# A product-key expert layer: for two of nine tiles the second expert table is streamed once instead of gathered

## The chip, the cores and the metric

One Trainium2 chip, one of its cores. The metric is the device time of one execution in microseconds (us), the median of several.

## The reference

One decoder layer over 1024 prompt tokens and 64 sample tokens (8 sequences of 8), model width 1024, everything float32. Before the part that matters here stand a projection, a pooling mixer, an attention with forget gates, and a gated merge, which gives `h`. The last part is the expert layer: every token picks 8 x 16 = 128 of 16384 experts, by the best 16 of 128 keys on either half, and then the best 16 of the 256 sums.

```python
def peer_chunk(xc, w_query, sub_keys, peer_u, peer_v):
    q = (xc @ w_query).reshape(C, PEER_HEADS, 2, D_KEY_HALF)
    s = jnp.einsum('chpd,hpnd->chpn', q, sub_keys)
    s1, i1 = lax.top_k(s[:, :, 0], PEER_TOPK)
    s2, i2 = lax.top_k(s[:, :, 1], PEER_TOPK)
    cand_s = (s1[..., :, None] + s2[..., None, :]).reshape(C, PEER_HEADS, PEER_TOPK * PEER_TOPK)
    cand_i = (i1[..., :, None] * N_KEYS + i2[..., None, :]).reshape(C, PEER_HEADS, PEER_TOPK * PEER_TOPK)
    top_s, top_pos = lax.top_k(cand_s, PEER_TOPK)
    idx = jnp.take_along_axis(cand_i, top_pos, axis=-1)
    g = jax.nn.softmax(top_s, axis=-1)
    u = peer_u[idx]                                   # peer_u, peer_v: 16384 x 1024
    a = jax.nn.gelu(jnp.einsum('cd,chkd->chk', xc, u), approximate=False)
    v = peer_v[idx]
    return jnp.einsum('chk,chkd->cd', g * a, v)

# y = h + peer_ffn(rmsnorm(h))
```

## The kernel before

Tokens are taken in nine tiles: eight of 128 prompt tokens and tile 4 of the 64 sample tokens, whose picks lie two to a row. Three groups of tiles, [0, 1], [2, 3, 4] and [5, 6, 7, 8], go through projection, mixers, merge and queries. The picks of all tiles are one sequence of 1088 (128 a tile, 64 for tile 4): for a pick GpSimd gathers one row of 4 KB per token from the first table and, six picks later, one from the second, into rings of eight buffers each. VectorE multiplies and sums the first with the token's row (`dot`), ScalarE applies gelu, and the row of the second is added with its weight either by TensorE, with a diagonal matrix that ScalarE makes of the weights, or by VectorE (`weigh`); a plan made from assumed costs decides which (`ON_DVE`). The mixer stages of the next group, and the choice of experts of the next tile, are spread as slots over this sequence (`spread`): those of group 2 run beside the picks of tiles 2 to 4, and tiles 6 to 8 have only the choices of tiles 7 and 8 beside them. Each engine runs its part of this one order.

Of the kernel before, what the change touches and what calls it, by code (L numbers as in the profile page):

```python
# [22 lines left out]
def build(nc, x_prompt, x_sample, cache_k, cache_v, cache_logf, state_pool, page_table, norm_mix_g, w_in,  # L23
# [136 lines left out]


# [8 lines left out]
    assert NUNIT % RINGW == 0  # L170
    GMM = []
# [235 lines left out]

    def cost(stage, args):

        g = args[0] if args else LASTG  # L410
# [87 lines left out]
    ON_DVE, owed = [], 0.0  # L498
    for m in range(NPK):
        n, k = m + LAG, m - START[tile_of(m)]  # L500
        span = range(max(0, n - 8), n + 9)
        pe, dve = sum(pe_work[x] for x in span) / len(span), sum(dve_work[x] for x in span) / len(span)
        owed += max(0.0, min(1.0, (pe + 2.05 - dve - 1.35) / (2.05 + 1.3)))
        pick = k < 4 or (k > 4 and owed >= 0.5)
        owed -= pick
        ON_DVE.append(pick)
    CPE, CDV = [0], [0]
    for n in range(NPK):
        CPE.append(CPE[-1] + (not ON_DVE[n]))
        CDV.append(CDV[-1] + ON_DVE[n])  # L510


    with ExitStack() as top:
# [17 lines left out]
        iota16 = sb("iota16", [P, TOPK])  # L531
# [28 lines left out]
        cand_rest = sb("cand_rest", [P, TOPK * TOPK])  # L560
        eq = sb("eq", [P, 2, TOPK, TOPK])
        i16 = sb("i16", [P, 2, TOPK], U32)
# [11 lines left out]
        NI = 3  # L574
# [14 lines left out]
        R0 = sb("R0", [P, 4096])  # L589
        R1 = sb("R1", [P, 4096])  # L590
        R2 = sb("R2", [P, 2048])
        R3 = sb("R3", [P, 2080])
        R4 = sb("R4", [P, 2112])
        RW = sb("RW", [P, 8192])
# [80 lines left out]
        def w_rows(x):  # L675
# [8 lines left out]

        pb = top.enter_context(nc.psum_tensor("pb", [P, 6, 512], F32))
# [3 lines left out]
        c_sel, c_rcnt, c_i2, c_hr, c_mem, c_one, gain_in, ones_out, sk_in, skT_d, skT_c = (  # L689
            sem(x) for x in ("c_sel", "c_rcnt", "c_i2", "c_hr", "c_mem", "c_one", "gain_in", "ones_out", "sk_in", "skT_d", "skT_c"))  # L690
# [6 lines left out]
        von_d, q1_in = sem("von_d"), sem("q1_in")  # L697
# [12 lines left out]
        st_d, ex_d, pv_d, o_c, l_in, l_d, lb_d, o_s = (  # L710
            sem(x) for x in ("st_d", "ex_d", "pv_d", "o_c", "l_in", "l_d", "lb_d", "o_s"))
# [24 lines left out]

        def run_slot(stages, slot):
# [12 lines left out]
        with nc.Block() as block:  # L750
            @block.gpsimd
            def _(pool):
                pool.memset(ident[:], 0.0).then_inc(c_mem, 1)
                pool.memset(identb[:], 0.0).then_inc(c_mem, 1)
                pool.memset(causal[:], 0.0).then_inc(c_mem, 1)
                pool.memset(causal8[:], 0.0).then_inc(c_mem, 1)
                pool.memset(rep_q[:], 0.0).then_inc(c_mem, 1)
                pool.memset(same_head[:], 0.0).then_inc(c_mem, 1)
                pool.memset(causalT[:], 0.0).then_inc(c_mem, 1)
                pool.wait_ge(c_mem, 7)  # L760
# [14 lines left out]
                pool.iota(iota16[:], pattern=[[1, TOPK]], base=0, channel_multiplier=0,  # L775
                          allow_small_or_imprecise_dtypes=True).then_inc(c_sel, 1)

                for n in range(NPK + LAG):
# [14 lines left out]
                    if m >= 0:  # L793
                        t = tile_of(m)
                        if m >= RING:
                            if ON_DVE[m - RING]:
                                pool.wait_ge(v_dve, CDV[m - RING] + 1)
                            else:
                                pool.wait_ge(v_pe, CPE[m - RING] + 1)
                        k = m - START[t]  # L800
                        pool.indirect_dma_start(  # L801
                            out=vbuf[:, m % RING, :], out_offset=None, in_=peer_v[0],
                            in_offset=bass.IndirectOffsetOnAxis(ap=idx[:, t % NI, k:k + 1], axis=0),
                        ).then_inc(v_in[m % RING], 16)

            @block.sync
            def _(sp):
# [41 lines left out]
                def q_ones(g):  # L849
                    free_mixers(g)  # L850
                    if g == 0:
# [4 lines left out]
                                 ones_dram.rearrange("a n -> (a n)").unsqueeze(0)[:, 0:n]).then_inc(q1_in, 16)  # L856
# [55 lines left out]
                def kh_load(g, turn, h):  # L912
                    o = KHO[g, turn, h]
                    if turn == 0 and h == 0:
# [3 lines left out]
                        sp.wait_ge(aug_in, 32 * g + 32)  # L918
# [16 lines left out]
                def l_load(g):  # L935
                    sp.wait_ge(o_c, 2 * H * (g + 1))
                    sp.wait_ge(mix_d, NG * g + NG)
                    sp.dma_start(linv[:, 0:NP_[g]], qT(g)[DH:DH + 1, :, :]).then_inc(l_in, 16)
# [87 lines left out]
                def tile_load(t):  # L1026
# [8 lines left out]
                    if t >= 2:  # L1035
                        sp.wait_ge(y_out[par], 16 * (t // 2))
                    sp.dma_start(acc[0:rows_of(t), par, :], h_dram[r, :]).then_inc(acc_in[par], 16)

                def picks(n):
                    for t in range(NT + 1):  # L1040
                        if n == (max(0, START[t] - 11) if t in FIRST else START[t] - 64):
                            tile_load(t)
                        if n == ENDS[t] + LAG + 3:
                            sp.wait_ge(y_d, t + 1)
                            dst = yp_out[blk(t) * P:(blk(t) + 1) * P, :] if t != S else ys_out
                            sp.dma_start(dst, acc[0:rows_of(t), t % 2, :]).then_inc(y_out[t % 2], 16)
# [13 lines left out]
            def _(pe):  # L1060
                def x_turn(i):
                    g, rows, b0 = TG[i], rows_of(i), 2 * (i % 2)
                    pe.wait_ge(xs_d, i + 1)
                    if i == FIRST[g]:
                        pe.wait_ge(c_sel, 9)
# [11 lines left out]
                def sk_turn(c):  # L1077
                    if c == 0:
                        pe.wait_ge(c_sel, 9)
# [98 lines left out]
                def sc(g, h, r):  # L1178
                    qi, qb, k0, kn = SG[g][r]
                    o, first = SCO[g, h, r], SCO[g, 0, 0]  # L1180
                    if o == first:
# [6 lines left out]
                        pe.wait_ge(q1_in, 16 * (g + 1))  # L1188
                        pe.wait_ge(aug_in, 32 * (g + 1))
# [19 lines left out]
                def st(g, h, c):  # L1209
# [3 lines left out]
                    if o == first:  # L1213
                        pe.wait_ge(row_d, g + 1)
                        pe.wait_ge(row_in, 16 * (g + 1))
# [24 lines left out]
                def lb(g, gg):  # L1240
                    pe.wait_ge(l_d, g + 1)
                    if gg == 0:
                        pe.wait_ge(c_hr, 1)
# [152 lines left out]

                def fold():

                    pe.wait_ge(v_dve, CDV[ENDS[S]])
                    for half in range(2):  # L1400
                        ins = pe.matmul(pY[0:TS, half, :], ident2[:], acc[:, S % 2, half * 512:(half + 1) * 512],
# [3 lines left out]
                def picks(n):  # L1405
# [3 lines left out]
                    if not 0 <= m < NPK or ON_DVE[m]:  # L1409
                        return  # L1410
                    t, rows = tile_of(m), rows_of(tile_of(m))
                    first = CPE[m] == CPE[START[t]]
                    if first and t:
                        pe.wait_ge(y_d, t)
                    pe.wait_ge(v_in[m % RING], 16 * (m // RING + 1))
                    pe.wait_ge(dg_d, CPE[m] + 1)
                    for half in range(2):
                        ins = pe.matmul(pY[0:rows, half, :], dg[:, CPE[m] % RDG, 0:rows],  # L1418
                                        vbuf[:, m % RING, half * 512:(half + 1) * 512],
# [7 lines left out]
                         "s_mm": s_mm}, picks)  # L1427

            @block.scalar
            def _(act):  # L1430
# [79 lines left out]
                def u_cp(g, gg):  # L1510
                    Np, b = NP_[g], 3 + gg % 2
                    act.wait_ge(u_d, NG * g + gg + 1)
                    if gg < 2:
# [3 lines left out]
                        act.wait_ge(aug_in, 32 * g + 32)  # L1517
# [37 lines left out]
                def kt_cp(b, p):  # L1555
# [3 lines left out]
                    if b == 0 and p == 1:  # L1559
                        act.wait_ge(l_in, 16 * (SGRP + 1))  # L1560
# [72 lines left out]

                def picks(n):
# [7 lines left out]
                    if 0 <= m < NPK and not ON_DVE[m]:  # L1642
# [8 lines left out]
                act.wait_ge(c_sel, 9)  # L1651
# [3 lines left out]
                ins.then_inc(c_i2, 1)  # L1655
                act.wait_ge(c_i2, 1)
# [3 lines left out]
                         "q_cp": q_cp, "q_load": q_load, "s_cp": s_cp, "gexp": gexp}, picks)  # L1660

            @block.vector
            def _(dve):
# [34 lines left out]
                def v_ones(g):  # L1698
                    if g == 0:
                        dve.wait_ge(c_sel, 9)  # L1700
                        dve.reciprocal(rcnt[:], rcnt[:]).then_inc(c_rcnt, 1)
# [66 lines left out]
                def pool(g, gg):  # L1768
# [23 lines left out]
                    else:  # L1792
                        dve.wait_ge(aug_in, 32 * g + 32)
# [6 lines left out]
                    if g == 0:  # L1800
                        step(ins)
                        if gg == 0:
                            dve.wait_ge(c_rcnt, 1)
# [34 lines left out]
                def mx_row(g):  # L1838
                    n = H * NQ[g]
                    dve.wait_ge(mxT_d, g + 1)  # L1840
                    if g:
                        dve.wait_ge(row_in, 16 * g)
# [10 lines left out]
                def l_inv(g):  # L1853
                    dve.wait_ge(l_in, 16 * (g + 1))
# [10 lines left out]
                def kt_cp(b, p):  # L1865
# [3 lines left out]
                    if b == 0 and p == 0:  # L1869
                        dve.wait_ge(l_in, 16 * (SGRP + 1))  # L1870
# [143 lines left out]
                def fin_b(t, e):  # L2014
# [4 lines left out]
                    step(dve.tensor_reduce(half_i[R], eq[R], AX.X, ALU.add))  # L2019
                    dve.wait_ge(ge_d, n + 1)  # L2020
# [16 lines left out]
                def weights(q):  # L2037
                    t, k = tile_of(GRP * q), GRP * q - START[tile_of(GRP * q)]
                    dve.wait_ge(gel_d, q + 1)
                    if q >= 4 and CPE[GRP * (q - 3)]:  # L2040
                        dve.wait_ge(dg_d, CPE[GRP * (q - 3)])
                    dve.tensor_tensor(wgt[:, q % 4, :], gel[:, q % 2, :], gw[:, t % NI, k:k + GRP], ALU.mult  # L2042
                                      ).then_inc(w_d, 1)

                def weigh(m):
                    t = tile_of(m)
                    a = acc[:, t % 2, :]
                    if CDV[m] == CDV[START[t]]:
                        dve.wait_ge(acc_in[t % 2], 16 * (t // 2 + 1))
                        if t == S:  # L2050
                            step(dve.memset(acc[TS:P, t % 2, :], 0.0))
# [3 lines left out]
                    dve.wait_ge(v_in[m % RING], 16 * (m // RING + 1))  # L2055
                    dve.scalar_tensor_tensor(a, vbuf[:, m % RING, :], wgt[:, m // GRP % 4, m % GRP:m % GRP + 1], a,  # L2056
                                             ALU.mult, ALU.add).then_inc(v_dve, 1)

                def rows_done(t):
                    rows = rows_of(t)  # L2060
                    a = acc[0:rows, t % 2, :]
# [6 lines left out]
                    dve.tensor_tensor(a, pY[0:rows].rearrange("p a n -> p (a n)"), a, ALU.add).then_inc(y_d, 1)  # L2068

                def picks(n):  # L2070
# [6 lines left out]
                    for t in range(NT + 1):  # L2077
                        if n == ENDS[t] + LAG + 2:
# [8 lines left out]
                         "top_a": top_a, "top_b": top_b, "fin_a": fin_a, "fin_b": fin_b}, picks)  # L2087
# [35 lines left out]
```

## Time and profile before

| | |
|---|---|
| time, median of 3 runs | 3794.93 us (3776.26 to 3808.38) |
| the profiled execution | 3787.2 us |
| its span in the trace | 3785.2 us |
| TensorE busy | 3000.8 us, 79% |
| VectorE busy | 2686.9 us, 71% |
| ScalarE busy | 892.5 us, 24% |
| GpSimd busy | 2493.6 us, 66% |
| moved by DMA | 1326.53 MB, mean 350 GB/s |
| of it by the gathers' queue | 1140.99 MB, 78.9% of 16 DMA engines' span |

Busy time is the time in which an engine has an instruction in work; it is a mean over stages, so the stages are looked at one by one. The sums of tiles 0 to 8 are finished in the order of the tiles: tile 0 at 835 us, tile 1 at 1312 us, tile 4 at 2394 us and tile 8 at 3781 us.

### The profile page before, as it was taken

Reading aid. Unit: us, or ns where it says so; the run is one execution under the profiler, and the core shown is the slowest. Engines: PE = TensorE matmul, PEld = TensorE weight load, DVE = VectorE, ACT = ScalarE, POOL = GpSimd, SP = SyncE. Lnnn points to the kernel's source line nnn. Section 1 sums busy time; section 2 is a strip of 40 time slices with the busy share of each in tenths; the row PEclk is TensorE's granted clock in tenths of the full one; section 3 lists DMA queues with packets and bytes.
Section 4 is the critical chain, followed back from the end, with each engine's and each line's share of the span. In section 5 each row is a group of like instructions: output and inputs, shape, how many; then the busy total and the mean of one; then the engine's idle time right before and its main releaser. Section 6 shows DMA issues by size and latency. Waiting matters only on the chain. (4 is left out here: it accounts for less than half of the span.)

```text
span 3785.2 us, 30932 instructions
## 1 busy us (share of the span) xinstructions
PE 3000.8 (79%) x7908; PEld 1412.3 (37%) x7908; DVE 2686.9 (71%) x6159; ACT 892.5 (24%) x1921; POOL 2493.6 (66%) x2196
## 2 busy tenths in 40 slices
PE   6897898778896889887889789876667767766766
PEld 3575434445563544333334333322222222222222
DVE  1216787766778888898889788877567756765555
ACT  2102243311122234213423122222112212221111
POOL 0004755656787456568888776677777777777776
PEclk9698999877798989998989999999999989998889
DMA  5248999888999999999999999999999999999999
GB/s 144 66 141 329 391 353 315 290 318 318 340 403 404 392 345 336 345 337 357 347 371 382 403 407 402 379 370 357 384 399 398 358 398 396 374 366 408 409 409 375
DMA packets 444148, 1326.53 MB, mean 350 GB/s; under 512 B 63047, under 2 KB 108775, under 8 KB 443962
## 3 DMA queue, kind: packets, MB, share of 16 engines
q0 software_dynamic: 313344, 1140.99, 78.9%
q1 hardware_dynamic: 122693, 177.79, 13.9%
q10 hardware_dynamic: 7936, 5.77, 0.5%
q8 instruction: 66, 1.08, 0.1%
q14 instruction: 109, 0.89, 0.1%
HBM read 1296.15 MB, written 28.25 MB: 350 GB/s over the span
## 5 line engine op out<-in xcount | busy, mean ns | idle before, releaser
L1418 PE MATMUL pY<-vbuf,dg 128*128 128x512 f32 (+1 forms) x2936 | 1523.0, 652 | 511.7 <-DMA vbuf<-in_peer_v_dram,idx 419.7
L788 POOL DMA_INDIRECT ubuf<-in_peer_u_dram,idx x1088 | 1223.2, 1124 | 783.4 <-DVE idx L2024 331.7
L2034 DVE CUSTOM_DVE_ANT_0 ubuf<-ubuf,hnf 128x1024 f32<-128x1024 f32 x1088 | 1324.6, 1223 | 520.4 <-DMA ubuf<-in_peer_u_dram,idx 507.4
L801 POOL DMA_INDIRECT vbuf<-in_peer_v_dram,idx x1088 | 1267.6, 1165 | 493.6 <-issue 282.9
L1418 PEld LDWEIGHTS pY<-vbuf,dg 128*128 128x128 f32 (+1 forms) x2936 | 546.9, 201 | 1373.1 <-DMA vbuf<-in_peer_v_dram,idx 732.9
L2056 DVE SCALAR_TENSOR_TENSOR acc<-vbuf,wgt,acc 128x1024 f32<-128x1024 f32 x354 | 454.3, 1283 | 58.8 <-DMA vbuf<-in_peer_v_dram,idx 52.8
L1648 ACT ACTIVATE dg<-ident,wgt 128x128 f32<-128x128 f32 (+1 forms) x734 | 266.3, 392 | 895.8 <-DVE wgt L2042 890.9
L1332 PE MATMUL pb<-R,RW 128*128 128x256 f32 (+2 forms) x1152 | 367.6, 479 | 18.1 <-DMA RW<-in_w_in_dram 13.4
L1332 PEld LDWEIGHTS pb<-R,RW 128*128 128x128 f32 x1152 | 223.5, 195 | 159.4 <-issue 104.1
L1640 ACT ACTIVATE gel<-dots 128x4 f32<-128x4 f32 x272 | 56.3, 207 | 949.2 <-DVE dots L2034 948.8
L1376 PE MATMUL pb<-R,RW 128*128 128x256 f32 (+2 forms) x768 | 253.4, 484 | 14.2 <-DMA RW<-in_w_query_dram 13.4
L1102 PE MATMUL pb<-RW,R 128*128 128x512 f32 (+1 forms) x432 | 195.1, 599 | 0.8 <-DVE R L1693 0.8
L1376 PEld LDWEIGHTS pb<-R,RW 128*128 128x128 f32 x768 | 148.7, 198 | 110.9 <-issue 70.4
L1640 ACT ACT_TABLE_LOAD x130 | 166.8, 1283 | 2.5 <-issue 0.2
L1348 PE MATMUL pb<-RW,R 128*128 128x512 f32 (+1 forms) x288 | 133.2, 620 | 29.9 <-DVE R L1942 17.1
L1102 PEld LDWEIGHTS pb<-RW,R 128*128 128x128 f32 (+1 forms) x432 | 78.7, 186 | 99.3 <-issue 98.0
L1221 PE MATMUL pb<-R,RW 67*128 67x256 f32 (+1 forms) x224 | 86.9, 506 | 19.3 <-DMA RW<-c_scratch 19.3
L1237 PE MATMUL pb<-RW 128*65 128x256 f32 (+1 forms) x224 | 86.7, 517 | 11.8 <-ACT RW L1553 10.4
L1348 PEld LDWEIGHTS pb<-RW,R 128*128 128x128 f32 (+1 forms) x288 | 54.6, 193 | 105.6 <-issue 78.7
L1198 PE MATMUL pb<-RW,R 66*128 66x512 f32 (+2 forms) x192 | 80.5, 538 | 13.0 <-DMA RW<-c_scratch 7.1
L2034 DVE DVE_READ_ACCUMULATOR2_ANT dots<- 128x1 f32 x1088 | 88.7, 82 | 0.0
L1626 ACT ACTIVATE s_sb<-pb 128x256 f32<-128x256 f32 (+1 forms) x72 | 27.5, 382 | 258.1 <-PE pb L1393 258.1
(224 smaller groups left out, 2268.3 us busy)
## 6 DMA issues: line engine op xcount, KB each, us to landing
RW<-in_w_in_dram SPq DMA_DIRECT2D x12, 2048.0 KB, 18.2
RW<-in_w_in_dram SPq DMA_DIRECT2D x24, 1024.0 KB, 12.0
RW<-in_w_query_dram SPq DMA_DIRECT2D x24, 1024.0 KB, 26.1
ubuf<-in_peer_u_dram,idx POOLq DMA_INDIRECT x1088, 7.8
vbuf<-in_peer_v_dram,idx POOLq DMA_INDIRECT x1088, 7.8
RW<-in_w_out_dram SPq DMA_DIRECT2D x12, 1024.0 KB, 9.4
R<-in_x_prompt_dram SPq DMA_DIRECT2D x16, 512.0 KB, 9.3
RW<-in_cache_k_dram SPq DMA_DIRECT2D x32, 256.0 KB, 6.4
```

Of the source, the lines that this page charges most:

```text
L788: pool.indirect_dma_start(out=ubuf[:, n % RING, :], out_offset=None, in_=peer_u[0], in_offset=bass.IndirectOffsetOnAxis(ap=idx[:, t % NI, ...
L801: pool.indirect_dma_start(out=vbuf[:, m % RING, :], out_offset=None, in_=peer_v[0], in_offset=bass.IndirectOffsetOnAxis(ap=idx[:, t % NI, ...
L1102: ins = pe.matmul(pb[0:rows, 2 + o % 3, :], xnT(g)[:, c, cols(i)], wr[j % 2][:, c, :], start=(c == 0), stop=(c == KD - 1))
L1221: ins = pe.matmul(pb[:, o % 2, 0:n], kh[:, kho % 2, c * P:(c + 1) * P], qT(g)[:, h, q0:q0 + n], start=True, stop=not diag)
L1332: ins = pe.matmul(pb[:, out % 5, 0:N], w_four(x)[:, d % NG, kk * P:(kk + 1) * P], rhs, start=(d == 0), stop=(d == last))
L1348: ins = pe.matmul(pb[0:rows, b0 + half, :], mixedT(g)[:, c, cols(i)], w_rows(12 + c // 2)[:, c % 2, half * 512:(half + 1) * 512], start=(c ...
L1376: ins = pe.matmul(pb[:, 2 * (e % 2) + c, 0:N_[g]], w_cols(x)[:, d, c * P:(c + 1) * P], hnT(g)[:, d, :], start=(d == 0), stop=(d == KD - 1))
L1418: ins = pe.matmul(pY[0:rows, half, :], dg[:, CPE[m] % RDG, 0:rows], vbuf[:, m % RING, half * 512:(half + 1) * 512], start=first, stop=(t ! ...
L1640: act.activation(gel[:, q % 2, :], dots[:, q % 2, :], ACT.Gelu).then_inc(gel_d, 1)
L1648: act.activation(dg[:, CPE[m] % RDG, 0:rows], eye[:, 0:rows], ACT.Copy, scale=wgt[:, m // GRP % 4, m % GRP:m % GRP + 1]).then_inc(dg_d, 1)
L2034: dve.tensor_tensor_reduce(ubuf[:, n % RING, :], ubuf[:, n % RING, :], hnf[:, par, :], 1.0, 0.0, ALU.mult, ALU.add, dots[:, q % 2, n % GRP ...
L2056: dve.scalar_tensor_tensor(a, vbuf[:, m % RING, :], wgt[:, m // GRP % 4, m % GRP:m % GRP + 1], a, ALU.mult, ALU.add).then_inc(v_dve, 1)
```

## The change

Tiles 3 and 5 no longer gather from the second table. Their weights `g * a` stay in `gw`. From the end of tile 5 on, beside the picks of tiles 6 to 8, a new chain of slots runs. The number of each picked expert is split into a = number / 128 and b = number mod 128, and a, b and the weight are transposed. For each token two matrices over its 128 picks are made on VectorE, one-hot in a and weighted one-hot in b; TensorE multiplies them, which gives the token's weights over all 128 x 64 experts of one half of the b, and ScalarE puts them into `dw`. Then for each b the 128 rows (a, b) of the second table, 512 KB, come by a plain DMA into one of three buffers, and TensorE multiplies them with the weights of both tiles (four matmuls 128x512), summed in PSUM over all 128 b. At last `h` is loaded and added. The extra work takes the memory of the mixer stages, which is free by then. The slots of the mixers are spread by an assumed time of 2.6 us a gathered pick and 1.5 us a pick of tiles 3 and 5, the plan of VectorE and TensorE additions is computed anew, `cand_rest` shares memory with `eq`, `idx` and `gw` have four buffers instead of three, and some semaphores are merged, with their counts.

```diff
+    PASSES = [(3, 5)]
+    DENSE = [t for pair in PASSES for t in pair]
+    GATHERED = [t for t in range(NT + 1) if t not in DENSE]
+    NB = NK // 2
+    NTOK = 4
+    NPIECE = 2 * P // NTOK
+    NEV = NPIECE // 2
+    OHR, VRR = 3, 3
...
+    def dense(ps):
+        for j in range(2):
+            put(j, "d_ab", ps, j)
+            put(j + 1, "d_T", ps, j)
+            put(j + 2, "d_cp", ps, j)
+        at = 3
+        for half in range(2):
+            for p in range(NPIECE):
+                put(at + p, "oh", ps, half, p)
+                put(at + p + 1, "wm", ps, half, p)
+                if p % 2:
+                    put(at + p + 1, "we", ps, half, p // 2)
+            at += NPIECE + 2
+            for b in range(NB):
+                put(at + b - 2, "vl", ps, NB * half + b)
+                put(at + b, "dm", ps, NB * half + b)
+            at += NB
+        for j in range(2):
+            put(at - 2 + j, "hl", ps, j)
+            put(at + 1 + j, "dy", ps, j)
+            put(at + 2 + j, "ys", ps, j)
...
     def cost(stage, args):
+        if stage in ("dm", "wm", "d_T"):
+            return {"dm": 4.2, "wm": 0.9, "d_T": 0.7}[stage], 0
+        if stage in ("oh", "dy", "d_ab"):
+            return 0, {"oh": 1.3, "dy": 1.3, "d_ab": 0.9}[stage]
...
+        passed = list(itertools.accumulate([0.0] + [2.6 if tile_of(n) in AO else 1.5 for n in range(n0, n1)]))
+        n = 0
         for slot, wt in zip(slots, weights):
-            DUE.setdefault(n0 + int((n1 - n0) * run / total), []).append(slot)
+            while passed[n + 1] <= passed[-1] * run / total:
+                n += 1
+            DUE.setdefault(n0 + n, []).append(slot)
...
+    for ps, pair in enumerate(PASSES):
+        spread(dense(ps), ENDS[pair[1]] + 4, NPK - 6 if ps + 1 == len(PASSES) else ENDS[PASSES[ps + 1][1]] + 4)
...
     for m in range(NPK):
+        if tile_of(m) not in AO:
+            ON_DVE.append(False)
+            ON_PE.append(False)
+            continue
...
                     m = n - LAG
-                    if m >= 0:
+                    if m >= 0 and tile_of(m) in AO:
...
+                    sp.dma_start(vr[u % VRR], vtab[:, b, :]).then_inc(wu_in[u % VRR], 16)
...
+                def wm(ps, half, p):
+                    o = (2 * ps + half) * NPIECE + p
+                    pe.wait_ge(oh_d, NT_D + o + 1)
+                    if p % 2 == 0:
+                        pe.wait_ge(we_d, NT_D + o // 2)
+                    for a in range(NTOK):
+                        c = (p % 2 * NTOK + a) * NB
+                        ins = pe.matmul(pb[:, 4, c:c + NB], oh_a[o % OHR][:, a, :], oh_b[o % OHR][:, a, :],
+                                        start=True, stop=True)
+                    ins.then_inc(wm_d, 1)
+
+                def dm(ps, b):
+                    u = ps * (NK + 2) + b
+                    if b % NB == 0:
+                        pe.wait_ge(we_d, NT_D + NEV * (2 * ps + b // NB + 1))
+                    pe.wait_ge(wu_in[u % VRR], vr_in(u))
+                    for j in range(2):
+                        for half in range(2):
+                            ins = pe.matmul(pb[:, 2 * j + half, :], dw[j][:, b % NB, :],
+                                            vr[u % VRR][:, half * 512:(half + 1) * 512], start=(b == 0), stop=(b == NK - 1))
+                    ins.then_inc(dm_d, 1)
...
+                def we(ps, half, e):
+                    o = (2 * ps + half) * NEV + e
+                    act.wait_ge(wm_d, NT_D + 2 * o + 2)
+                    if e == 0 and o:
+                        act.wait_ge(dm_d, NB * (2 * ps + half))
+                    j, t0 = e // (NEV // 2), e % (NEV // 2) * 2 * NTOK
+                    act.activation(dw[j][:, :, t0:t0 + 2 * NTOK], pb[:, 4, :].rearrange("p (t b) -> p b t", b=NB),
+                                   ACT.Copy).then_inc(we_d, 1)
...
+                def oh(ps, half, p):
+                    o = (2 * ps + half) * NPIECE + p
+                    j, t0 = divmod(p * NTOK, P)
+                    if o >= OHR:
+                        dve.wait_ge(wm_d, NT_D + o - OHR + 1)
+                    shape = [P, NTOK, NK]
+                    dve.tensor_tensor(oh_a[o % OHR], iota[:].unsqueeze(1).to_broadcast(shape),
+                                      dT[:, j, 0, t0:t0 + NTOK].unsqueeze(2).to_broadcast(shape), ALU.is_equal)
+                    for a in range(NTOK):
+                        t = t0 + a
+                        ins = dve.tensor_scalar(oh_b[o % OHR][:, a, :], iota[:, half * NB:(half + 1) * NB],
+                                                dT[:, j, 1, t:t + 1], dT[:, j, 2, t:t + 1], ALU.is_equal, ALU.mult)
+                    ins.then_inc(oh_d, 1)
```

## Rows read from the trace of the kernel before

**Rows 1.** Busy time by stage: us, each engine (instructions), TensorE clock, DMA share, GB/s.

```profile
1312.00:2394.00 1082.00, 945.06 (x2314) 406.86 (x2315) 932.14 (x2063) 327.22 (x595) 772.45 (x641) 0.93 0.99 368
2394.00:2750.00 356.00, 262.38 (x560) 100.45 (x558) 254.78 (x683) 82.40 (x207) 274.03 (x243) 0.97 0.98 369
2750.00:3781.00 1031.00, 720.43 (x1420) 261.19 (x1420) 665.08 (x1489) 181.71 (x514) 791.41 (x756) 0.93 1.00 392
```

**Rows 2.** Waits, 1312 to 2394 us, then 2750 to 3781 us.

```profile
DVE ubuf L2034 <- DMA ubuf<-in_peer_u_dram,idx: 29.1, 28, 3.7
...
DVE ubuf L2034 <- DMA ubuf<-in_peer_u_dram,idx: 340.1, 260, 4.1
PE pY L1418 <- DMA vbuf<-in_peer_v_dram,idx: 307.9, 271, 12.8
```

**Rows 3.** Groups of instructions, 1312 to 2394 us; then DMA packets, 2750 to 3781 us.

```profile
L1418 PE MATMUL pY<-vbuf,dg 128*128 128x512 f32 (+1 forms) x588 | 304.3, 648 | 65.8 <-ACT dg L1648 46.8 <-DMA vbuf<-in_peer_v_dram,idx 18.9
L2056 DVE SCALAR_TENSOR_TENSOR acc<-vbuf,wgt,acc 128x1024 f32<-128x1024 f32 x174 | 223.4, 1284 | 24.7 <-DMA vbuf<-in_peer_v_dram,idx 22.6
...
DMA packets 112522, 403.69 MB, mean 392 GB/s; under 512 B 12506, under 2 KB 14554, under 8 KB 112483
```

More of the change, by code:

```diff
@@ L157, in tile_of, with y_upto @@
         return [t for t in range(NT + 1) if START[t] <= n < ENDS[t]][0]
+    PASSES = [(3, 5)]
+    DENSE = [t for pair in PASSES for t in pair]
+    assert S not in DENSE and NPICK == P and D == 1024
+    GATHERED = [t for t in range(NT + 1) if t not in DENSE]
+    AO = {t: k for k, t in enumerate(GATHERED)}
+    def y_upto(par):
+        return len([t for t in GATHERED if AO[t] % 2 == par])
+    CV = [0]
+    for n in range(NPK):
+        CV.append(CV[-1] + (tile_of(n) in AO))
+    VPICK = [n for n in range(NPK) if tile_of(n) in AO]
+    NB = NK // 2
[3 more added lines that the diff above has]
+    OHR, VRR = 3, 3
+    NT_D = 2 * len(PASSES)
     RINGW, NWO = 4, 4
@@ L170, in build, with vr_in @@
     assert NUNIT % RINGW == 0
+    def vr_in(u):
+        return 16 * (GN * NUNIT // RINGW + u // VRR + 1)
     GMM = []
@@ L506, in build @@
         ON_DVE.append(pick)
+        ON_PE.append(not pick)
     CPE, CDV = [0], [0]
     for n in range(NPK):
-        CPE.append(CPE[-1] + (not ON_DVE[n]))
+        CPE.append(CPE[-1] + ON_PE[n])
         CDV.append(CDV[-1] + ON_DVE[n])
@@ L683, in build @@
         sk = R1[:, 0:NPC * P].rearrange("n (a k) -> n a k", k=P)
+        dw = [R[:, j * NB * P:(j + 1) * NB * P].rearrange("p (b t) -> p b t", t=P) for j in range(2)]
+        DV0 = 2 * NB * P
+        assert len(PASSES) == 1 and VRR <= RINGW
+        vr = [R[:, DV0 + k * D:DV0 + (k + 1) * D] for k in range(VRR)]
+        DO0 = DV0 + VRR * D
+        OHN = NTOK * (NK + NB)
+        oh_a = [R[:, DO0 + k * OHN:DO0 + k * OHN + NTOK * NK].rearrange("p (t a) -> p t a", t=NTOK) for k in range(OHR)]
+        oh_b = [R[:, DO0 + k * OHN + NTOK * NK:DO0 + (k + 1) * OHN].rearrange("p (t b) -> p t b", t=NTOK)
+                for k in range(OHR)]
+        DT0 = DO0 + OHR * OHN
+        dT = R[:, DT0:DT0 + 6 * P].rearrange("p (j x t) -> p j x t", j=2, x=3)
+        assert DT0 + 6 * P <= 22624
+        ab_f = [R[:, DO0 + j * OHN:DO0 + j * OHN + 2 * P].rearrange("p (x k) -> p x k", x=2) for j in range(2)]
+        ab_i = [R[:, DO0 + j * OHN + 2 * P:DO0 + j * OHN + 4 * P].bitcast(U32).rearrange("p (x k) -> p x k", x=2)
+                for j in range(2)]
+        vtab = peer_v[0].rearrange("(a b) d -> a b d", b=NK)
         pb = top.enter_context(nc.psum_tensor("pb", [P, 6, 512], F32))
         pY = top.enter_context(nc.psum_tensor("pY", [P, 2, 512], F32))
-        c_sel, c_rcnt, c_i2, c_hr, c_mem, c_one, gain_in, ones_out, sk_in, skT_d, skT_c = (
-            sem(x) for x in ("c_sel", "c_rcnt", "c_i2", "c_hr", "c_mem", "c_one", "gain_in", "ones_out", "sk_in", "skT_d", "skT_c"))
+        c_sel, c_hr, c_one, gain_in, ones_out, sk_in, skT_d, skT_c = (
+            sem(x) for x in ("c_sel", "c_hr", "c_one", "gain_in", "ones_out", "sk_in", "skT_d", "skT_c"))
         dve_s, act_s = sem("dve_s"), sem("act_s")
@@ L709, in build @@
             sem(x) for x in ("sc_d", "mx_d", "mxc_d", "mxT_d", "row_d", "row_in"))
-        st_d, ex_d, pv_d, o_c, l_in, l_d, lb_d, o_s = (
-            sem(x) for x in ("st_d", "ex_d", "pv_d", "o_c", "l_in", "l_d", "lb_d", "o_s"))
+        st_d, ex_d, pv_d, o_c, l_d, lb_d, o_s = (
+            sem(x) for x in ("st_d", "ex_d", "pv_d", "o_c", "l_d", "lb_d", "o_s"))
         lf_in = [sem("lf_in0"), sem("lf_in1")]
@@ L735, in build @@
         y_out = [sem("y_out0"), sem("y_out1")]
+        oh_d, wm_d, we_d, dm_d, dy_d = (sem(x) for x in ("oh_d", "wm_d", "we_d", "dm_d", "dy_d"))
         def run_slot(stages, slot):
@@ L1395, in s_mm, with d_turn @@
                     ins.then_inc(s_d, 1)
+                def d_turn(ps, j):
+                    k, t = 2 * ps + j, PASSES[ps][j]
+                    pe.wait_ge(oh_d, k + 1)
+                    pe.wait_ge(w_d, ENDS[t] // GRP)
+                    if k:
+                        pe.wait_ge(we_d, k)
+                    for x in range(3):
+                        src = ab_f[j][:, x, :] if x < 2 else gw[:, t % NI, :]
+                        ins = pe.transpose(pb[:, 4, x * P:(x + 1) * P], src, ident[:])
+                    ins.then_inc(wm_d, 1)
[8 more added lines that the diff above has]
+                                        start=True, stop=True)
+                    ins.then_inc(wm_d, 1)
+                def dm(ps, b):
+                    u = ps * (NK + 2) + b
+                    if b == 0:
+                        pe.wait_ge(q_c, PH * GN)
+                    if b % NB == 0:
[6 more added lines that the diff above has]
+                    ins.then_inc(dm_d, 1)
                 def fold():
@@ L1400, in fold @@
                     for half in range(2):
-                        ins = pe.matmul(pY[0:TS, half, :], ident2[:], acc[:, S % 2, half * 512:(half + 1) * 512],
+                        ins = pe.matmul(pY[0:TS, half, :], ident2[:], acc[:, AO[S] % 2, half * 512:(half + 1) * 512],
                                         start=False, stop=True)
@@ L1426, in _ @@
                          "s_pT": s_turn, "s_o": s_outputs, "gb": gates, "h_mm": h_mm, "hn_T": hn_turn, "q_mm": q_mm,
-                         "s_mm": s_mm}, picks)
+                         "s_mm": s_mm, "d_T": d_turn, "wm": wm, "dm": dm}, picks)
             @block.scalar
@@ L1641, in picks @@
                     m = n - LAGD
-                    if 0 <= m < NPK and not ON_DVE[m]:
+                    if 0 <= m < NPK and ON_PE[m]:
                         rows = rows_of(tile_of(m))
@@ L1659, in _ @@
                          "kt_cp": kt_cp, "s_ex": s_ex, "sig": sig, "h_sq": h_sq, "h_sd": h_sd, "hT_cp": hT_cp,
-                         "q_cp": q_cp, "q_load": q_load, "s_cp": s_cp, "gexp": gexp}, picks)
+                         "q_cp": q_cp, "q_load": q_load, "s_cp": s_cp, "gexp": gexp, "d_cp": d_cp,
+                         "we": we}, picks)
             @block.vector
@@ L2060, in rows_done @@
                     rows = rows_of(t)
-                    a = acc[0:rows, t % 2, :]
+                    a = acc[0:rows, AO[t] % 2, :]
                     if t == S:
@@ L2068, in rows_done, with d_ab, dy @@
                     dve.tensor_tensor(a, pY[0:rows].rearrange("p a n -> p (a n)"), a, ALU.add).then_inc(y_d, 1)
+                def d_ab(ps, j):
+                    t = PASSES[ps][j]
+                    num = idx[:, t % NI, :]
+                    ints = ab_i[j]
+                    if ps == 0 and j == 0:
+                        dve.wait_ge(q_d, PH * GN)
+                        dve.wait_ge(s_d, SN[FIRST[LASTG], PH - 1] + 1)
+                        for par in range(2):
+                            dve.wait_ge(q_st[par], 16 * QST[LASTG, PH - 2 + par])
+                    dve.tensor_scalar(ints[:, 0, :], num, 7, None, ALU.logical_shift_right)
+                    step(dve.tensor_scalar(ints[:, 1, :], num, NK - 1, None, ALU.bitwise_and))
+                    dve.tensor_copy(ab_f[j], ints).then_inc(oh_d, 1)
+                def oh(ps, half, p):
+                    o = (2 * ps + half) * NPIECE + p
+                    j, t0 = divmod(p * NTOK, P)
+                    if p == 0 and half == 0:
+                        dve.wait_ge(we_d, NT_D)
+                    if o >= OHR:
[8 more added lines that the diff above has]
+                    ins.then_inc(oh_d, 1)
+                def dy(ps, j):
+                    u = ps * (NK + 2) + NK + j
+                    dve.wait_ge(dm_d, NK * (ps + 1))
+                    dve.wait_ge(wu_in[u % VRR], vr_in(u))
+                    dve.tensor_tensor(vr[u % VRR], vr[u % VRR], pb[:, 2 * j:2 * j + 2, :].rearrange("p a n -> p (a n)"),
+                                      ALU.add).then_inc(dy_d, 1)
                 def picks(n):
@@ L2077, in picks @@
                     for t in range(NT + 1):
-                        if n == ENDS[t] + LAG + 2:
+                        if t in AO and n == ENDS[t] + LAG + 2:
                             rows_done(t)
```

168 lines of the change are left out of this document (99 added, 69 removed).

## The prediction

> Tiles 3 and 5 lie in stages with different limits. In the stretch that ends with tile 4 (1312 to 2394 us) two mixing stages' work runs beside the picks: TensorE is busy 945 and VectorE 932 of 1082 us, and the wait that costs VectorE's dot products most is only 29 us of gathers, so the engines bind [rows 1, 2]. Tile 5 and everything behind it is bound by the gathers: DMA share 0.98 to 1.00 at 369 to 392 GB/s [rows 1], and both engines wait for them: 340 us before the dot products, 308 before the pick matmuls in the last 1031 us [rows 2].
>
> Removed: 256 gathers from the second table of 0.52 MB each, 134 MB; added: one pass of 67 MB. All of it falls into the last three tiles.
>
> Stretch to tile 4: 128 picks lose about 70 VectorE additions of 1.28 us (90 us) and 58 pairs of matmuls at about 2.07 us (304 us over some 147 pairs, 120 us) [rows 3]. Spread over both engines at today's 87% use that is about -120 us. Tile 5: its gathers halve, VectorE then needs 128 dots of 1.3 us plus the next tile's choice, about 270 us against 356: -85 us. Last three tiles: 404 MB become 471; at 392 GB/s that is 1200 us against 1031 [rows 1, 3]. TensorE gets 128 times 4 matmuls of 1.04 us (530 us) and about 115 us of weight building on 720 busy us, VectorE 166 us of one-hots on 665 [rows 1]. More additions must go to VectorE; each engine then holds about 1100 us, close behind DMA. With some stalls I take +185 us.
>
> Sum: -120 -85 +185 = -20 us.
>
> The strongest way to the other side: the streamed half MB blocks, only three buffers deep, arrive late among the gathers, and the two nearly full engines and DMA don't overlap in the last three tiles, so these take 1290 us and the kernel 3850 us.
>
> I predict 3775 us, 3700 to 3850. Faster by over 1%: 0.38; within 1%: 0.40; slower by over 1%: 0.22.

## The result and the profile after

| | before | after |
|---|---|---|
| time, median of 20 runs each | 3790.83 us | 3811.7 us (3798.66 to 3827.08) |
| ratio, 95% interval | | 1.0058 (1.0042 to 1.0075) |
| TensorE busy | 3000.8 us | 2922.0 us |
| VectorE busy | 2686.9 us | 2961.0 us |
| moved by DMA | 1326.53 MB | 1259.49 MB |

The kernel moves 67 MB less and takes 21 us more. The forecast was 20 us less. Of the page of the changed kernel, its first part (busy time, share of the span, instructions), the DMA shares and rates in 40 slices, the clock, and the DMA issues (KB each, median us to landing):

```profile
span 3807.9 us, 32174 instructions
PE 2922.0 (77%) x8622; PEld 1511.5 (40%) x8622; DVE 2961.0 (78%) x6884; ACT 825.7 (22%) x1656; POOL 2264.6 (59%) x1940
...
PEclk9698999877798989899799996559998899998888
DMA  6258999898899999889899997789899999899999
GB/s 143 63 143 325 393 360 314 289 330 326 326 399 403 389 329 321 300 295 317 289 314 359 405 391 242 261 311 365 289 384 409 409 409 368 296 372 409 409 409 366
DMA packets 425722, 1259.49 MB, mean 331 GB/s; under 512 B 60999, under 2 KB 106727, under 8 KB 425530
...
R<-in_peer_v_dram SPq DMA_DIRECT2D x128, 512.0 KB, 6.8
```

The mean rate fell from 350 to 331 GB/s: what was saved in bytes was lost in rate. The slices show where: 289 to 329 in tiles 2 and 3, 242 and 261 in tile 5, and two holes (289 and 296) ahead of and between stretches of 409 in the last third.

A tile is counted here from its first dot product to that of the next one (the last tile to its last dot product), in us:

```
tile        0    1    2    3    4    5    6    7    8   last dot product at
before    480  469  456  418  212  367  356  356  328   3769
after     476  470  508  271  222  264  417  429  405   3792
```

Until tile 2 little differs (4 us or less a tile). Busy time by stage, with the same columns as rows 1: tiles 2 to 4, tile 5, and tiles 6 to 8. First the kernel before, cut at these tile borders:

```profile
1277.00:2363.00 1086.00, 947.48 (x2361) 415.52 (x2360) 935.83 (x2077) 330.86 (x601) 778.31 (x647) 0.93 0.99 368
2363.00:2730.00 367.00, 276.30 (x600) 105.91 (x599) 273.42 (x749) 86.39 (x213) 277.57 (x245) 0.97 0.99 373
2730.00:3769.00 1039.00, 724.34 (x1421) 262.49 (x1420) 672.69 (x1501) 181.01 (x512) 805.19 (x768) 0.93 1.01 393
```

Then the changed kernel:

```profile
1276.00:2277.00 1001.00, 855.53 (x2141) 380.50 (x2142) 859.43 (x2050) 320.62 (x551) 599.45 (x518) 0.91 0.94 335
2277.00:2541.00 264.00, 48.07 (x126) 22.63 (x124) 249.53 (x699) 44.14 (x92) 151.57 (x124) 0.58 0.78 258
2541.00:3792.00 1251.00, 971.03 (x2826) 479.87 (x2826) 1049.65 (x2305) 167.07 (x420) 895.39 (x765) 0.89 0.98 380
```

The differences are -85, -103 and +212 us, +24 in all. In tiles 2 to 4 the two engines are busy 856 and 859 of 1001 us, and DMA is down to 335 GB/s. But these three tiles are not alike. By tile, the kernel before and then the changed one:

```profile
1277.00:1733.00 456.00, 399.72 (x1057) 188.94 (x1055) 394.89 (x1009) 136.30 (x272) 289.72 (x253) 0.93 0.96 346
1733.00:2151.00 418.00, 360.16 (x861) 152.49 (x862) 363.29 (x719) 147.13 (x238) 337.23 (x266) 0.92 1.00 373
2151.00:2363.00 212.00, 187.61 (x444) 74.10 (x443) 177.66 (x352) 47.44 (x92) 151.36 (x130) 0.95 1.03 405
...
1276.00:1784.00 508.00, 433.30 (x1137) 202.22 (x1138) 419.97 (x1031) 155.57 (x295) 289.16 (x259) 0.91 0.92 318
1784.00:2055.00 271.00, 227.25 (x541) 96.76 (x540) 250.30 (x623) 108.85 (x160) 163.84 (x129) 0.90 0.91 312
2055.00:2277.00 222.00, 194.98 (x467) 81.52 (x466) 189.16 (x400) 56.20 (x97) 146.45 (x131) 0.93 1.03 403
```

In tile 3 of the kernel before, DMA was full as well (share 1.00, 373 GB/s), with both engines 86 to 87% busy; without its second gathers the share is 0.91 and VectorE is 92% busy. Tile 4 lost no gathers and has DMA full in both kernels (405 and 403 GB/s), so "bound by the engines" fits tiles 2 and 3 of the changed kernel and not tile 4. Tile 5 has changed its limit: VectorE is busy 250 of 264 us and DMA runs at 258 GB/s. The waits say the same (engine, line, waited for: us in total, times, longest); in tiles 2 and 3 of the changed kernel GpSimd, which issues the gathers, waits most for buffers that VectorE's dot products still hold:

```profile
POOL ubuf L882 <- DVE dots L2208: 159.5, 80, 11.1
```

The last three tiles of the changed kernel, cut roughly where the one-hot building (second and fourth row) and the streaming (third and fifth row) run; to be exact, one-hots are made from 2561 to 2771 and from 3168 to 3378 us, and the streamed blocks are multiplied from 2774 to 3166 and from 3380 us on:

```profile
2541.00:2625.00 84.00, 55.89 (x241) 36.91 (x242) 72.31 (x183) 14.24 (x38) 63.85 (x62) 0.78 1.02 402
2625.00:2810.00 185.00, 162.33 (x625) 93.26 (x625) 181.98 (x549) 47.58 (x112) 118.26 (x105) 0.96 0.89 312
2810.00:3185.00 375.00, 296.69 (x671) 127.54 (x669) 299.25 (x594) 41.80 (x101) 269.98 (x231) 0.90 1.03 409
3185.00:3370.00 185.00, 156.26 (x667) 95.97 (x666) 182.93 (x550) 47.66 (x113) 118.50 (x106) 0.94 0.89 320
3370.00:3792.00 422.00, 299.86 (x628) 126.18 (x626) 313.18 (x432) 15.78 (x58) 324.82 (x262) 0.84 1.02 405
```

They alternate: while one-hots are made VectorE is busy 182 of 185 us and DMA falls to 312 and 320 GB/s; while the table streams DMA is full at 409 and 405 and both engines have idle time. The hole is deepest where the next tile's choice of experts, also on VectorE, runs beside the one-hots (second and third row below). Before the choice begins DMA is still full, and after it ends, with VectorE busy without a gap, DMA is at 352 GB/s:

```profile
2561.00:2625.00 64.00, 54.12 (x235) 35.91 (x236) 60.40 (x159) 13.03 (x34) 48.42 (x47) 0.87 1.03 408
2625.00:2771.00 146.00, 123.99 (x528) 75.56 (x528) 143.77 (x447) 39.68 (x92) 89.50 (x79) 0.94 0.86 296
3200.00:3330.00 130.00, 108.02 (x456) 65.71 (x456) 128.21 (x395) 35.95 (x82) 80.59 (x72) 0.93 0.85 297
3330.00:3378.00 48.00, 42.56 (x189) 26.47 (x189) 48.00 (x125) 9.60 (x25) 35.21 (x33) 0.94 0.96 352
```

What was added in the last three tiles, by groups of instructions (busy, mean ns | idle before):

```profile
L1547 PE MATMUL pb<-R 128*128 128x512 f32 x1024 | 461.9, 604 | 1.4 <-ACT R L1803 0.7 <-DMA R<-in_peer_v_dram 0.6
...
L1534 PE MATMUL pb<-R 128*128 128x64 f32 x1024 | 142.2, 286 | 49.7 <-DVE R L2272 48.8 <-ACT R L1803 0.8
...
L2272 DVE TENSOR_SCALAR R<-iota,R 128x64 f32<-128x64 f32 x512 | 127.1, 327 | 0.0
L2268 DVE TENSOR_TENSOR R<-iota,R 128x512 f32<-128x512 f32 x128 | 88.5, 691 | 0.6
```

The streamed blocks don't come late: TensorE's matmuls on them (L1547) waited 0.6 us for their loads in all. The one-hots cost VectorE 127 + 89 = 216 us. Besides, the plan gave VectorE more of the additions of gathered rows, 200 instead of 44 (first the kernel before, then the changed one); only 6 of the 200 start between 2625 and 2810 us:

```profile
L2056 DVE SCALAR_TENSOR_TENSOR acc<-vbuf,wgt,acc 128x1024 f32<-128x1024 f32 x44 | 56.5, 1284 | 5.1 <-DMA vbuf<-in_peer_v_dram,idx 2.2
...
L2231 DVE SCALAR_TENSOR_TENSOR acc<-vbuf,wgt,acc 128x1024 f32<-128x1024 f32 x200 | 256.9, 1285 | 75.7 <-DMA vbuf<-in_peer_v_dram,idx 69.4
```

The picture to be tested: removed gathers give back little because their stages turn to the engines' pace, and everything added stands in the stage that DMA binds. The first four experiments are about the last three tiles, the last two about what was given back. Each is one edit to the changed kernel. Each was timed beside the kernel before, which took 3787 us then, against 3791 us beside the changed kernel; so the differences of two medians given below are up to 10 us off from those by the ratios to before (70, 65 and 55 us are 63, 59 and 48 by the ratios).

### The profile page after: what moved, and what is told of

Read it like the earlier page. It is cut to its first block and busy times, and to the rows that moved or that the text cites. A ratio compares the mean times of both kernels' runs of the same rounds, so it can differ in the third digit from the quotient of the medians.

```text
span 3807.9 us, 32174 instructions
## 1 busy us (share of the span) xinstructions
PE 2922.0 (77%) x8622; PEld 1511.5 (40%) x8622; DVE 2961.0 (78%) x6884; ACT 825.7 (22%) x1656; POOL 2264.6 (59%) x1940
## 2 busy tenths in 40 slices
DMA packets 425722, 1259.49 MB, mean 331 GB/s; under 512 B 60999, under 2 KB 106727, under 8 KB 425530
## 5 line engine op out<-in xcount | busy, mean ns | idle before, releaser
L882 POOL DMA_INDIRECT ubuf<-in_peer_u_dram,idx x1088 | 1280.4, 1177 | 1026.2 <-DVE dots L2208 429.0
L895 POOL DMA_INDIRECT vbuf<-in_peer_v_dram,idx x832 | 981.3, 1179 | 500.8 <-PE pY L1573 255.8
L1573 PE MATMUL pY<-vbuf,dg 128*128 128x512 f32 (+1 forms) x1596 | 849.9, 664 | 281.0 <-DMA vbuf<-in_peer_v_dram,idx 213.9
L1573 PEld LDWEIGHTS pY<-vbuf,dg 128*128 128x128 f32 (+1 forms) x1596 | 304.5, 206 | 636.6 <-issue 386.3
L1547 PE MATMUL pb<-R 128*128 128x512 f32 x1024 | 461.9, 604 | 1.4 <-ACT R L1803 0.7
L1449 PE MATMUL pb<-R 128*128 128x256 f32 (+2 forms) x1152 | 366.4, 480 | 24.8 <-DMA R<-in_w_in_dram 20.9
L1547 PEld LDWEIGHTS pb<-R 128*128 128x128 f32 x1024 | 198.5, 197 | 264.7 <-issue 242.1
L1449 PEld LDWEIGHTS pb<-R 128*128 128x128 f32 x1152 | 223.2, 195 | 165.7 <-issue 107.5
L1493 PE MATMUL pb<-R 128*128 128x256 f32 (+2 forms) x768 | 255.4, 487 | 25.3 <-DMA R<-in_w_query_dram 24.6
L1820 ACT ACTIVATE dg<-ident,wgt 128x128 f32<-128x128 f32 (+1 forms) x399 | 149.3, 389 | 496.1 <-DVE wgt L2217 489.0
L1493 PEld LDWEIGHTS pb<-R 128*128 128x128 f32 x768 | 149.4, 199 | 122.8 <-issue 73.5
L1220 PE MATMUL pb<-R 128*128 128x512 f32 (+1 forms) x432 | 196.0, 604 | 1.1 <-DVE R L1865 0.8
L1534 PEld LDWEIGHTS pb<-R 128*128 128x128 f32 x1024 | 140.6, 205 | 118.5 <-DVE R L2272 82.3
L1534 PE MATMUL pb<-R 128*128 128x64 f32 x1024 | 142.2, 286 | 49.7 <-DVE R L2272 48.8
L1465 PE MATMUL pb<-R 128*128 128x512 f32 (+1 forms) x288 | 132.2, 620 | 36.3 <-DVE R L2114 29.0
L2272 DVE TENSOR_SCALAR R<-iota,R 128x64 f32<-128x64 f32 x512 | 127.1, 327 | 0.0
```

The lines of the kernel that those rows point to most:

```text
L882: pool.indirect_dma_start(out=ubuf[:, n % RING, :], out_offset=None, in_=peer_u[0], in_offset=bass.IndirectOffsetOnAxis(ap=idx[:, t % NI, ...
L895: pool.indirect_dma_start(out=vbuf[:, v % RING, :], out_offset=None, in_=peer_v[0], in_offset=bass.IndirectOffsetOnAxis(ap=idx[:, t % NI, ...
L1220: ins = pe.matmul(pb[0:rows, 2 + o % 3, :], xnT(g)[:, c, cols(i)], wr[j % 2][:, c, :], start=(c == 0), stop=(c == KD - 1))
L1449: ins = pe.matmul(pb[:, out % 5, 0:N], w_four(x)[:, d % NG, kk * P:(kk + 1) * P], rhs, start=(d == 0), stop=(d == last))
L1493: ins = pe.matmul(pb[:, 2 * (e % 2) + c, 0:N_[g]], w_cols(x)[:, d, c * P:(c + 1) * P], hnT(g)[:, d, :], start=(d == 0), stop=(d == KD - 1))
L1534: ins = pe.matmul(pb[:, 4, c:c + NB], oh_a[o % OHR][:, a, :], oh_b[o % OHR][:, a, :], start=True, stop=True)
```

## Experiment 1: the gathers gone, the pass left out

The chain of slots keeps its places in the order, but without one-hots, weights, streamed blocks and matmuls.

```diff
-        return [slots.get(s, []) for s in range(max(slots) + 1)]
+        left_out = ("oh", "wm", "we", "vl", "dm")
+        return [[x for x in slots.get(s, []) if x[0] not in left_out] for s in range(max(slots) + 1)]
```

(the loads of `h` wait for the last transposes instead of the last matmuls, and the closing addition becomes a multiplication by 1)

> Left out: one-hots, the weights built from them, the streamed table and its matmuls, so tiles 3 and 5 end as h alone. Theory A (the two sides have two prices: 134 MB of gathers leave stages in which VectorE and TensorE bind and give back about 190 us; everything added stands in the last three tiles and costs about 210 us there): 3600 us, ratio to before 0.945 to 0.955, the last three tiles back at about 1050 us. Rival B (the last three tiles are longer for another reason too, such as the lower mean TensorE clock of 0.87, the new spreading or the merged semaphores): at least 3650 us, the last three tiles clearly over 1100 us.

Measured: 3604.14 us, ratio to before 0.9511 (0.9477 to 0.9545). Tiles 2 to 5 take 508, 270, 227 and 260 us as with the pass, the last three and their end 1048 us:

```profile
2544.00:3592.00 1048.00, 720.07 (x1404) 260.19 (x1405) 672.36 (x1510) 180.55 (x513) 815.31 (x764) 0.92 1.00 388
```

Theory A holds. Removing 134 MB gives 187 us (3791 - 3604), the pass costs 208 us (3812 - 3604). Of the lower mean clock and the other small edits little can be left: these tiles took 1039 us in the kernel before, and the 9 us more stay unexplained.

## Experiment 2: the one-hots left out

```diff
-                    dve.tensor_tensor(oh_a[o % OHR], ...)
-                    for a in range(NTOK):
+                    if o < OHR:
+                        dve.tensor_tensor(oh_a[o % OHR], ...)
+                    for a in range(NTOK) if o < OHR else (NTOK - 1,):
...
-            return 0, {"oh": 1.3, "dy": 1.3, "d_ab": 0.9}[stage]
+            return 0, {"oh": 0.3, "dy": 1.3, "d_ab": 0.9}[stage]
```

> The one-hot matrices are made only three times; after that one 128x64 operation in a slot of four tokens remains on VectorE, and the plan is told 0.3 us for it instead of 1.3. Matmuls, copies and the streamed table stay. Theory A1 (while one-hots are built VectorE binds, at 98% busy, and DMA runs at 316 GB/s instead of 409, so about 400 us of building lose some 80 us of DMA time): 60 to 90 us less than the changed kernel, about 3735 us, ratio to before 0.98 to 0.99; the last three tiles near 1160 us, which is 475 MB at 409 GB/s. Rival (the bytes of the stream or TensorE set the whole of the last three tiles, the one-hots only fill idle time): 20 us less at most, about 3795 us.

Measured: 3741.56 us, ratio to before 0.9893 (0.9859 to 0.9926), 70 us less than the changed kernel. The last three tiles take 1177 us, and the hole in the DMA rate (312 GB/s between 2625 and 2810 us) is nearly closed:

```profile
2541.00:3718.00 1177.00, 929.33 (x2730) 466.98 (x2730) 922.68 (x1828) 158.70 (x395) 869.09 (x763) 0.89 1.02 402
...
2625.00:2810.00 185.00, 170.02 (x621) 94.01 (x620) 166.27 (x430) 46.45 (x105) 140.22 (x129) 0.98 1.01 393
```

Theory A1 holds: the one-hots cost about 70 us of the end, since they stop the gathers and not because VectorE was the limit everywhere. Not all of the edit is the one-hots: told of the lower cost, the plan gave VectorE 224 additions in these tiles instead of 200. The hole was deepest where a choice of experts ran beside the one-hots; building them where no choice runs was not tried. With free one-hots the change would have been a gain of 1%.

## Experiment 3: a quarter of the stream

```diff
-                    sp.dma_start(vr[u % VRR], vtab[:, b, :]).then_inc(wu_in[u % VRR], 16)
+                    sp.dma_start(vr[u % VRR][0:32, :], vtab[0:32, b, :]).then_inc(wu_in[u % VRR], 16)
```

> Of each streamed block of 128 rows only 32 are loaded (17 MB instead of 67); all matmuls, one-hots and waits stay. Theory A2 (in the two stretches with the stream DMA is full at 409 GB/s and binds): 50 MB at 409 GB/s are 123 us, of which 90 to 120 us show, so about 3700 us, ratio to before 0.97 to 0.98; VectorE and TensorE then have under 10% idle in those stretches. Rival (TensorE's 512 added matmuls bind there, in one order with the picks' matmuls): under 30 us less, about 3790 us or more.

Measured: 3746.64 us, ratio to before 0.9903 (0.987 to 0.9936), 65 us less: above the rival's 30 and below the 90 that theory A2 gave. The trace tells why it is less. First the stretch from 2810 us, then the DMA queues from 2543 to 3726 us (kind: packets, MB, share of 16 engines), of this kernel:

```profile
2810.00:3185.00 375.00, 314.46 (x786) 142.35 (x784) 329.56 (x699) 51.81 (x123) 283.15 (x251) 0.94 1.02 379
...
q0 software_dynamic: 109838, 399.95, 91.4%
q1 hardware_dynamic: 7584, 22.03, 5.8%
```

and the same queues of the changed kernel from 2541 to 3792 us:

```profile
q0 software_dynamic: 109832, 399.94, 83.1%
q1 hardware_dynamic: 19872, 72.36, 14.6%
```

DMA is still full (share 1.02), but at 379 instead of 409 GB/s. Two things took back part of what 50 MB less should have given. Blocks of 32 partitions cost more for a byte: 22.03 MB in 5.8% of 1183 us (69 us) are 321 GB/s, against 72.36 MB in 14.6% of 1251 us (183 us), 396 GB/s; at 396 the 22 MB would have taken 13 us less. The larger part is in the gathers' queue: the same 400 MB took 91.4% of 1183 us instead of 83.1% of 1251, 1081 us of DMA time instead of 1040, 42 us more. Together DMA's time fell by 114 - 42 = 72 us, near the 65 measured. The Trainium skill, "SBUF — State Buffer", section "Door 1: The DMA port swizzle", says in its table by partition range that partitions 0 to 31 reach only 8 of 16 ports, at 189 GB/s instead of 328 for 1 MiB. The trace agrees in direction for the narrow blocks (321 against 396 GB/s), but no run shows the ports, nor why the gathers took longer.

So DMA's time binds where the stream runs, and the edit took away less of it than its 50 MB. The size in the expectation was too simple, and so was its idle time: VectorE idles 12% and TensorE 16% in that stretch, where under 10% was expected.

## Experiment 4: a quarter of the matmuls

```diff
+                            if 0 < b < NK - 1 and (j, half) != (0, 0):
+                                continue
                             ins = pe.matmul(pb[:, 2 * j + half, :], dw[j][:, b % NB, :],
```

> Of the four matmuls for each streamed block one is left (all four for the first and the last block), about 390 us less of TensorE work; the loads, one-hots and the plan stay. Theory A2 (DMA binds where the stream runs): under 25 us less than the changed kernel, 3790 to 3812 us. Rival (TensorE binds, or its blocks of four matmuls hold up the picks' matmuls and so the ring of gathers): 80 us or more less, about 3730 us or below.

Measured: 3812.85 us, ratio to before 1.0088 (1.0054 to 1.0121), as the changed kernel within the noise. TensorE is busy 716 instead of 971 us in the last three tiles, and these take 1249 instead of 1251 us, at the same 380 GB/s:

```profile
2545.00:3794.00 1249.00, 715.88 (x2070) 352.18 (x2070) 1049.22 (x2305) 167.08 (x419) 861.31 (x764) 0.76 0.98 380
```

The rival falls: 255 us of TensorE's busy time less are worth nothing here. That it was 255 and not the expected 390 us has a reason in the trace: what stayed ran at a lower granted clock (0.76 instead of 0.89), and a streamed matmul took 800 ns instead of 604. It is now TensorE that waits for the blocks, 85 us:

```profile
L1549 PE MATMUL pb<-R 128*128 128x512 f32 x268 | 182.4, 800 | 86.0 <-DMA R<-in_peer_v_dram 85.3 <-ACT R L1805 0.7
```

## Experiment 5: the mixers spread evenly again

Tile 2 became 51 us longer, though none of its picks changed.

```diff
-        passed = list(itertools.accumulate([0.0] + [2.6 if tile_of(n) in AO else 1.5 for n in range(n0, n1)]))
+        passed = list(itertools.accumulate([0.0] + [1.0 for n in range(n0, n1)]))
```

> The slots of the mixers are spread evenly over the picks again, as in the kernel before, and not by 2.6 and 1.5 us a pick; all else is the changed kernel. Theory C (tiles 2 to 4 are bound by the sum of the work on VectorE and TensorE, so the spreading only moves it between the tiles): tile 2 falls from 508 to about 456 us, tile 3 rises from 271 to about 320 us, tile 4 ends within 15 us of the changed kernel, and the whole within 0.5% of it, 3795 to 3825 us. Rival (the 51 us that tile 2 got longer are lost by the new spreading): tile 2 falls and tile 3 stays near 271 us, 3775 us or less.

Measured: 3805.4 us, ratio to before 1.0052 (1.0029 to 1.0075), no difference to the changed kernel's 1.0058. Tiles 2 to 5 take 457, 321, 211 and 270 us instead of 508, 271, 222 and 264:

```profile
1276.00:1736.00 460.00, 402.94 (x1059) 190.67 (x1058) 398.29 (x1013) 136.76 (x276) 292.94 (x258) 0.93 0.97 347
1736.00:2057.00 321.00, 280.71 (x704) 119.46 (x705) 256.88 (x632) 134.26 (x201) 174.59 (x136) 0.93 0.87 286
```

What theory C forecast came: the slots only move between tiles 2 and 3, and the new spreading lost nothing. In tile 3, without its second gathers, DMA runs at 286 GB/s beside engines 80 to 87% busy, and this other spreading gave none of it back. That VectorE and TensorE together set the pace there is argued from their busy shares; no run took work off them in tiles 2 and 3.

## Experiment 6: half the dot product in tile 5

```diff
+                    W = D // 2 if t == 5 else D
-                    dve.tensor_tensor_reduce(ubuf[:, n % RING, :], ubuf[:, n % RING, :], hnf[:, par, :], 1.0, 0.0,
+                    dve.tensor_tensor_reduce(ubuf[:, n % RING, 0:W], ubuf[:, n % RING, 0:W], hnf[:, par, 0:W], 1.0, 0.0,
```

> The dot products of tile 5 alone take 512 of the 1024 elements; gathers and all else stay. Theory D (in tile 5 VectorE binds, busy 250 of 264 us, so half of its removed gathers' DMA time is not given back): VectorE has about 70 us less, tile 5 takes 200 to 215 us instead of 264, the whole about 3755 us. Rival (tile 5 runs at the pace of the single gather, by its landing or by GpSimd's issue, about 150 us busy, or by the loads of the next tile's queries): tile 5 stays above 245 us, the whole above 3795 us.

Measured: 3756.27 us, ratio to before 0.9931 (0.9906 to 0.9956), 55 us less than the changed kernel. Tile 5 takes 204 instead of 264 us, and DMA's rate rises from 258 to 327 GB/s:

```profile
2277.00:2482.00 205.00, 49.48 (x130) 23.01 (x128) 178.89 (x692) 45.50 (x93) 124.35 (x121) 0.60 0.91 327
```

Theory D holds: VectorE binds tile 5 once half of its gathers are gone. Of the 71 us it is relieved of, 60 show in the tile and 55 (48 by the ratios) at the end.

## Why the prediction was wrong

**The main cause.** The change takes 134 MB of gathers out of tiles 3 and 5 and adds a pass of 67 MB, with its one-hots and matmuls, to tiles 6 to 8. With the pass left out the kernel took 3604 us: the removal gives 187 us and the pass costs 208 us, together +21 us, where 205 and 185 were forecast. The removal gives back little: at the 409 GB/s that DMA reached when full, 134 MB would be 328 us, but in tile 3 both engines were already 86 to 87% busy (that they set the pace once the gathers are gone is argued from VectorE's 92% there, not tested), and in tile 5 VectorE takes over as the limit (250 of 264 us busy, DMA at 258 GB/s; with the dot products of that tile halved it took 204 us and the kernel 55 us less). The pass is paid in full: its stage had DMA full before (share 1.01 at 393 GB/s), and where one-hots are built beside the next tile's choice of experts it makes VectorE the limit as well (144 of 146 us busy, DMA at 296 GB/s).

**"Up to tile 4, 120 us less": too much.** Measured -85 us. The step took the removed work, 90 us of VectorE and 120 us of TensorE, and spread it over both at the old use of 87%. The counts came out: VectorE made 105 additions instead of 174 (70 fewer were assumed), TensorE 88 pairs of matmuls instead of 147. But the busy times fell by 76 and 92 us, not by 90 and 120, so the work that stayed took longer on TensorE (granted clock 0.91 instead of 0.93 of full speed, as one visible difference), and the engines' use went from 0.87 to 0.86: (856 + 859) / 2 / 1001. I had held the rest of the work and the use constant. I had also taken the engines as the one limit before, and they were not: in tile 3 DMA's share was 1.00, in tile 4 it was 1.03 before and after. That tile 2 took 51 us more is no loss of its own: with the mixers spread evenly again it fell to 457 us, tile 3 rose from 271 to 321, and the whole did not move (ratio to before 1.0052 against 1.0058).

**"Tile 5, 85 us less": right.** Measured -103 us, by the named limit: VectorE's dots and the next choice, forecast as 270 us, took 264. Most of the 18 us between the two numbers is the border: the stage was 356 us long between finished sums and is 367 us between dot products.

**"The last three tiles, 185 us more": too little, and partly for the wrong reason.** Measured +212 us. I priced the bytes at the old mean rate (471 MB at 392 GB/s, 1200 us) and gave stalls 15 us. In fact there are two regimes that alternate. Where the table streams, DMA runs at 409 GB/s, better than I took. Where one-hots are made, VectorE is 98% busy and DMA falls to 312 to 320 GB/s in two stretches of 185 us, and to 296 and 297 for 146 and 130 us of them, with a choice of experts beside. With the one-hots left out the three tiles took 1177 instead of 1251 us, close to 475 MB / 409 GB/s = 1161 us. So +212 is 122 (bytes, full speed) + 74 (one-hots) + 16 (rest). The one-hots were also under-sized: 216 us on VectorE instead of 166, which came from the plan's assumed 1.3 us for four tokens. The 512 operations of 128x64 were busy 127 us, more than the 89 us of the 128 operations of 128x512, though these write twice as many elements. TensorE's terms were off both ways, the streamed matmuls 462 us instead of 530 and the weight building 142 instead of 115, and changed nothing. The true error is to have put three resources side by side as totals over 1200 us (DMA 1200, engines 1100 each) as though they overlapped evenly, when the order of the work puts VectorE's load into two blocks.

**The named way to the other side** (blocks that arrive late, engines and DMA that don't overlap) was half right: TensorE waited 0.6 us for blocks in all, the lack of overlap was real. What came late were the gathers: in the last three tiles the median from issue to landing rose from 7 to 17 us, with DMA full most of the time. TensorE's load was no part of it: with three quarters of the streamed matmuls left out it was busy 255 us less, and the kernel took 3813 us, as before that edit. With a quarter of the stream loaded it took 65 us less, so there DMA binds.

**The sum.** -120 -85 +185 against -85 -103 +212 in the traces. Each term was within 35 us; but the total was a small difference of large ones, and 35 + 27 - 18 = 44 us turn -20 into +24. The sign was not to be had from terms this coarse, and my chance of 0.38 for a gain of over 1% was too high for it. The measured 3812 us lies inside the stated range of 3700 to 3850, and a change within 1% had the largest chance, 0.40; but a range 150 us wide around a forecast of -20 says little, and the direction was wrong.

**What stays open.** In the kernel before, gathers alone ran at 371 and 368 GB/s with DMA share 0.98 to 0.99 in two stretches of about 200 us of the last three tiles, and at 408 or 409 GB/s in between and after. A choice of experts runs in most of both, but also in 70 us at 408 GB/s before the first, and no run here tells the cause. That the time was lost in the alternation was shown by taking the one-hots away, not by spreading them over the stream or moving them away from the choices, which wasn't tried. That the engines set the pace of tiles 2 and 3 was not tested either.

## What to carry to other kernels

Price removed traffic by the stage it leaves and added traffic by the stage it enters: 134 MB less and 67 MB more made this kernel slower, because the first stood where engines set the pace and the second where DMA did. A pass with a preparing and a streaming part has two limits in turn; compare resources in each part and not over the whole, for work that can't fill the other part's gaps adds its time. An engine's busy time is worth nothing until it binds: 255 us of TensorE taken away changed nothing, 71 us of VectorE taken from tile 5 gave 55.

## What the runs showed of the hardware

- One core's DMA held 409 GB/s for 375 us, with gathers and a streamed table mixed; of the 1259 MB of the whole run 1229 were read from HBM. The Trainium skill, "DMA: Bandwidth & Descriptors", section Specifications, gives about 358 GB/s as one core's limit at HBM and 435 GB/s for the fabric. The trace is above the first and below the second; the page's section Bandwidth calls 358 the share of a core while both cores of an HBM domain stream, and here one core ran.
- The streamed blocks read 128 rows of 4 KB that lie 512 KB apart, and no loss showed: 6.8 us median to landing in the midst of the gathers, and 396 GB/s for their queue's share of the time. The Trainium skill, "DMA: Bandwidth & Descriptors", section Latency and other measured facts, has 207 GB/s in each direction for copies of 16 KiB a partition at a pitch of 512 KiB, against 214 that it calls full, and a fall to 164 only at 2 MiB; at 512 KB the trace agrees that little is lost, and no run here has a wider pitch.
- In tile 5 TensorE was busy 48 of 264 us and its granted clock fell to a mean of 0.58 of 2.4 GHz, between its two levels of 1.2 and 2.4 GHz, and to 0.78 in the 84 us after it, where the kernel before had 0.97 in its tile 5. Little can have been lost by that: with the pass left out the clock fell as low (0.56 in tile 5), and the last three tiles took 1048 us against 1039.
